# Numbering and gathering the experts' rows two chunks ahead

## The chip, the cores and the metric
The kernel runs on one core of one Trainium2 chip. Times are device microseconds of a whole execution; the numbers below are medians of a few runs, and the profile is of one further execution.

## The reference
Two transformer blocks over 512 tokens of width 1024, all in float32. The first has two layers of pooling and differential attention with a gated feed-forward part. The second has sparse, dilated and memory attention and ends in a mixture of experts; only that last part matters here. For a routed token t, with g its best group of four experts and e one of the two best experts in that group:

```python
# t: (512, 1024); w1, w3: (16, 1024, 512); w2: (16, 512, 1024)
gp = softmax(t @ w_group + b_group);  g_w, g_sel = top_k(gp, 1)
sl = the four logits of group g_sel;   top_p, top_e = top_k(softmax(sl), 2)
top_p = top_p / sum(top_p)
combine[t, expert] = g_w * top_p            # zero for all other experts
for e in range(16):
    hid = silu(t @ w1[e]) * (t @ w3[e])
    out = out + combine[:, e:e + 1] * (hid @ w2[e])
```

The result is added to the residual, and a last normalization follows.

## The kernel before
Before the experts, the normalized rows of the 512 tokens are stored in HBM (xn_rows). Routing decides for each token two experts. The 1024 pairs of token and expert are sorted by expert into slots, in chunks of 128 slots; each chunk belongs to one expert, and a chunk may be partly empty. How many chunks there are is known at run time only (in the profiled execution sixteen, numbered 0 to 15), so the loop over chunks has a register as its bound on each engine: chunk 0 is written out, chunks 1 to the last but one are the loop, and the last chunk is written out again.

For chunk i the engines do the following.

- DVE makes a one-hot tile (`hot`, line 2720) that says which token sits in which slot. TensorE multiplies it with the token numbers (`slot_ids`, line 1331, four small matmuls into bank 5), and DVE turns the result into integer row numbers in `gid` (`row_numbers`, line 2726).
- Pool waits for the row numbers and gathers the 128 rows by an indirect DMA into the single tile `xg` (line 694). Ahead of it stands a product of one element per partition (`ahead`, line 689) and a drain.
- TensorE transposes the rows (`turn_rows`, line 1347); ACT rounds them (`xghi`, line 1864) and DVE subtracts to get the rest (`xglo`, line 2751), so that each float32 product is three products of rounded parts (lines 816 to 818).
- TensorE multiplies the rows with w1 and w3 (`into`, in four steps j = 0 to 3), transposes the hidden values (`turn_hidden`, line 1369) and multiplies them with w2 (`outof`, two steps).
- ACT stores the 128 result rows to HBM (line 1876); after the last chunk Pool gathers them back into the token order (line 712).

An expert's weights are 6 MB in six units of 1 MB. SyncE loads each unit in two DMAs of 512 KB (line 548) as soon as DVE has taken the rest of the unit that had the buffer. There is one buffer for each of the six units, so a unit of the next expert but one can only be loaded when that of the next has been split. Splitting a unit is one ACT instruction (line 1813, the rounded part) and one DVE instruction (line 2600, the rest).

The order within a chunk is written out by hand on each engine. TensorE: `into(i, 0)`, `slot_ids(i + 1)`, `into(i, 1)` to `into(i, 3)`, `turn_rows(i + 1)`, `outof(i - 1)`, `turn_hidden(i)`. DVE: one-hot tile and row numbers for chunk i + 1, the rests of unit 5 of chunk i - 1 and of units 0 to 2 of chunk i + 1, the hidden product (`mh`), `xglo` for chunk i + 1 twice, unit 3 of chunk i + 1, unit 4 of chunk i, and the rest of the hidden rows (`htlo`). ACT has the matching order: unit 5 of chunk i - 1, units 0 and 1 of chunk i + 1, silu, unit 2, `xghi` for chunk i + 1 twice, unit 3, unit 4 of chunk i, the results of chunk i - 1, `hthi`.

The gather of chunk i + 1 may overwrite `xg` because its row numbers can only come after `slot_ids(i + 1)`, which TensorE runs behind `turn_rows(i)`.

Of the kernel before, what the change touches and what calls it, by code (L numbers as in the profile page):

```python
# [9 lines left out]
ALU = mybir.AluOpType  # L10
ACT = mybir.ActivationFunctionType
AX = mybir.AxisListType

P = 128
SEQ = 512
TOK = SEQ // P
D = 1024
# [83 lines left out]
NORM_AT = (0, 0, 0, 0, 1, 2)  # L101
# [47 lines left out]
def build(nc, A, out):  # L149
    with ExitStack() as ctx:  # L150
        def sb(name, shape, dt=F32):
            return ctx.enter_context(nc.sbuf_tensor(name, shape, dt))

        def sem(name):
            return ctx.enter_context(nc.semaphore(name))


        def at(kb, name, shape, dt=F32):
            with ExitStack() as turn:
                if kb:  # L160
                    turn.enter_context(nc.sbuf_tensor("before_" + name, [P, int(kb * 256)], F32))
                return turn.enter_context(nc.sbuf_tensor(name, shape, dt))
# [4 lines left out]
        x = sb("x", [P, TOK, D])  # L167
# [42 lines left out]
        xnl = [at(16, "xn_layer", [P, TOK, D]), at(38, "xn_second", [P, TOK, D]), at(0, "xn_routed", [P, TOK, D])]  # L210
# [81 lines left out]
        ones = at(38.5, "ones", [P, P])  # L292
# [2 lines left out]
        gid = at(39.75, "gid", [P, 1], I32)  # L295
        rank4 = at(39.796875, "rank4", [P, 4])
        rowid = at(39.9375, "rowid", [P, TOK])
        ahead = at(39.96875, "ahead", [P, 1])
        xg = at(40, "xg", [P, D])
        yfin = at(46, "yfin", [P, 2 * TOK, D])  # L300
        rawx = [at(46 + 8 * n, f"rawx{n}", [P, UNIT]) for n in range(3)]
# [101 lines left out]
        s_xn = sem("routed_rows_stored")  # L403
        s_xg = sem("rows_gathered")
        gid_done = sem("row_numbers_done")

        class Ledger:

# [181 lines left out]
        def _(pool):  # L590
            def rows(dst, src, s):
                pool.dma_start(dst, src).then_inc(s, 16)
# [91 lines left out]

            def gather(i):

                pool.wait_ge(gid_done, i + 1)

                pool.tensor_tensor(ahead[:, 0:1], ones[:, 0:1], ones[:, 0:1], ALU.mult)
                pool.drain()  # L690
                gather_rows()

            def gather_rows():
                pool.indirect_dma_start(out=xg[:, :], out_offset=None, in_=xn_rows[:, :],
                                        in_offset=bass.IndirectOffsetOnAxis(ap=gid[:, 0:1], axis=0)).then_inc(s_xg, 16)
# [5 lines left out]
            pool.wait_ge(placed, 1)  # L701
            rows(og[:, :], A["g_final_2"].partition_broadcast(P), s_g)
            last = pool.value_load(ids[0:1, CHUNKS:CHUNKS + 1], min_val=SEQ * 2 // P - 1, max_val=CHUNKS - 2)
            with pool.Fori(0, last) as i:
                gather(i + 1)

            pool.wait_ge(s_y, 16 * last + 32)
            pool.tensor_tensor(ahead[:, 0:1], ones[:, 0:1], ones[:, 0:1], ALU.mult)
            pool.drain()
            for t in range(TOK):  # L710
                for k in range(2):
                    pool.indirect_dma_start(out=yfin[:, 2 * t + k, :], out_offset=None, in_=y_rows[:, :],
# [92 lines left out]
        def _(pe):  # L805
# [513 lines left out]
            for t in range(TOK + 1):  # L1319
                last = nc.tensor.matmul(bank[0][:, 0:(TOK + 1) * EXPERTS], (onesr if t else trir)[:, :],  # L1320
                                        memb[:, TOK - t:2 * TOK + 1 - t, :].rearrange("p t e -> p (t e)"),
                                        start=t == 0, stop=t == TOK)
# [5 lines left out]
            def free(b, n):  # L1328
                pe.wait_ge(bank_free[b], u[b] + n)

            def slot_ids(i):

                pe.wait_ge(hot_done, i + 1)
                if not isinstance(i, int) or i:
                    pe.wait_ge(gid_done, i)
                else:
                    free(5, 0)
                for t in range(TOK):
                    last = nc.tensor.matmul(bank[5][:, 0:2], hot[:, t, :], idr[:, t, :], start=t == 0, stop=t == TOK - 1)
                last.then_inc(bank_full[5], 1)  # L1340

            def turn_rows(i):
                pe.wait_ge(s_xg, 16 * (i + 2))
                for half in range(2):
                    free(2 + half, i)
                    for k in range(4):
                        last = nc.tensor.transpose(bank[2 + half][:, k * P:k * P + P], xg[:, 4 * half + k:D:KT], ident[:, :])  # L1347
                    last.then_inc(bank_full[2 + half], 1)
# [16 lines left out]
            def turn_hidden(i):  # L1365
                free(1, i + 1)
                free(4, i)
                for f in range(4):
                    last = nc.tensor.transpose(bank[4][:, f * P:f * P + P], mh[:, f:HID2:4], ident[:, :])
                last.then_inc(bank_full[4], 1)  # L1370
# [19 lines left out]
            def chunk(i, more_follow=True):  # L1390
                into(i, 0)
                if more_follow:
                    slot_ids(i + 1)
                for j in range(1, 4):
                    into(i, j)
                if more_follow:
                    turn_rows(i + 1)

                if not isinstance(i, int):
                    outof(i - 1)  # L1400
                turn_hidden(i)

            slot_ids(0)
            turn_rows(0)
            chunk(0)
            pe.wait_ge(placed, 1)
            last_chunk = pe.value_load(ids[0:1, CHUNKS:CHUNKS + 1], min_val=SEQ * 2 // P - 1, max_val=CHUNKS - 2)
# [7 lines left out]
        def _(act):  # L1415
# [14 lines left out]

            def square(m, t, ready):
                act.wait_ge(*ready)
                nc.scalar.activation(xnl[NORM_AT[m]][:, t, :] if m is not None else xg[:, :], x[:, t, :], ACT.Square,
                                     scale=D ** -0.5, accum_out=stat[:, 0, t:t + 1]).then_inc(sq_done, 1)
                act.wait_ge(sq_done, c.tick("sq"))
                nc.scalar.activation(stat[:, 1, t:t + 1], stat[:, 0, t:t + 1], ACT.Sqrt, bias=eps[:, 0:1])\
                    .then_inc(root_done, 1)
# [477 lines left out]
        def _(dve):  # L1915
# [674 lines left out]
            def split_expert(i, j, final=False):  # L2590

                if isinstance(i, int):
                    n = j + 1 if i == 0 and j < 4 else 5 + j if j < 4 else 9
                elif j < 4:
                    n = 6 * i + j - 1
                else:
                    n = 6 * i + j + (1 if final else 5)
                dve.wait_ge(hi_done, STATIC_UNITS + n)
                hi, lo = parts(STATIC_UNITS, j)
                v.tensor_tensor(lo, raw_of(STATIC_UNITS, j), hi.bitcast(F32), ALU.subtract).then_inc(split_done, 1)  # L2600
# [117 lines left out]
            def one_hots(i):  # L2718
                at_i = slice(i, i + 1) if isinstance(i, int) else bass.ds(i, 1)
                v.tensor_tensor(hot[:, :, :], slots[:, :].unsqueeze(1).to_broadcast([P, TOK, P]),  # L2720
                                keys[:, :, at_i].to_broadcast([P, TOK, P]), ALU.is_equal).then_inc(hot_done, 1)

            def row_numbers(i):

                full(5, i + 1)
                v.tensor_scalar(gid[:, :], bank[5][:, 0:1], -1.0, 0.0, ALU.add, ALU.max).then_inc(gid_done, 1)
# [20 lines left out]
            def rows_lo(n, k):  # L2747

                dve.wait_ge(nhi_done, N + 2 * n + k + 1)
                at_ = slice(4 * k, 4 * k + 4)  # L2750
                v.tensor_tensor(xglo[:, at_, :].rearrange("p k n -> p (k n)"), bank[2 + k][:, :],
                                xghi[:, at_, :].rearrange("p k n -> p (k n)").bitcast(F32), ALU.subtract)\
                    .then_inc(bank_free[2 + k], 1)

            def chunk(i, more_follow=True):
                first = isinstance(i, int)
                if more_follow:
                    one_hots(i + 1)
                    row_numbers(i + 1)
                if not first:  # L2760
                    split_expert(i - 1, 5)
                if more_follow:
                    for j in range(3):
                        split_expert(i + 1, j)
                done(0, i + 1)
                full(1, i + 1)
                v.tensor_tensor(mh[:, :], bank[1][:, :], msg[:, :], ALU.mult).then_inc(bank_free[1], 1)
                if more_follow:
                    rows_lo(i + 1, 0)
                    rows_lo(i + 1, 1)  # L2770
                    split_expert(i + 1, 3)
                split_expert(i, 4, not more_follow)
                dve.wait_ge(ht_hi, i + 1)
                v.tensor_tensor(htlo[:, :, :].rearrange("p k n -> p (k n)"), bank[4][:, :],
                                hthi[:, :, :].rearrange("p k n -> p (k n)").bitcast(F32), ALU.subtract)\
                    .then_inc(bank_free[4], 1)
# [2 lines left out]
            split_expert(0, 3)  # L2779
            rows_lo(0, 0)  # L2780
            rows_lo(0, 1)
            chunk(0)
            dve.wait_ge(placed, 1)
            last_chunk = v.value_load(ids[0:1, CHUNKS:CHUNKS + 1], min_val=SEQ * 2 // P - 1, max_val=CHUNKS - 2)
# [52 lines left out]
```

## Time and profile before

| | us |
|---|---|
| median of 3 runs | 2818.22 (2817.06 to 2818.96) |
| profiled execution, its own time | 2821.26 |
| span of that execution, first to last instruction | 2819.4 |
| PE busy in the span | 2615.2 (93%) |
| DVE busy | 1486.1 (53%) |
| ACT busy | 1085.5 (39%) |
| POOL busy | 131.7 (5%) |

The experts' chunks fill about the last 430 us of the span. In a group of the page, `x128` counts the instructions, then come busy microseconds and the mean nanoseconds of one, and behind the second bar the time in which the engine was idle just before them, with what ended it. In a timeline row the first number is the start from the beginning of the span, the second the length of the (merged) instructions, and in brackets stands the idle time ahead of them. In a row of windows the engines stand in the order PE, PEld, DVE, ACT, POOL, each with its busy time and number of instructions, and then PE's granted clock as a share of full speed, the mean busy share of the sixteen DMA engines and what they moved in GB/s.

### The profile page before, as it was taken

The page shows a single profiled execution, that of the slowest core. Times are in us where ns is not written, and L with a number is a line of the kernel's source. Part 1 is how long each engine was busy: PE and PEld are TensorE (multiplying, and loading weights), DVE is VectorE, ACT ScalarE, POOL GpSimd, SP SyncE. Part 2 cuts the span into 40 slices and gives each one's busy share as a digit, 9 for nine tenths or more (in the row PEclk, how much of TensorE's full clock was granted, in tenths as well). Part 3 has the DMA queues.
Part 4 walks back from the last instruction along what each step waited for, and adds up shares of the span by engine and source line. Part 5 has one row for each costly group of instructions (what it writes and reads, how often), then busy time and mean ns, then how long its engine had stood idle before and what let it go on. Part 6 is the DMA issues. An engine that isn't in the chain of part 4 may idle for free.

```text
span 2819.4 us, 32379 instructions
## 1 busy us (share of the span) xinstructions
PE 2615.2 (93%) x12030; PEld 2142.5 (76%) x12030; DVE 1486.1 (53%) x2352; ACT 1085.5 (39%) x1762; POOL 131.7 (5%) x151
## 2 busy tenths in 40 slices
PE   7999989999999999999999999999999995877885
PEld 5777877888877778888888787788867884666664
DVE  5445554444464466634444636566544454766765
ACT  5445333222244543432222333433333223655653
POOL 1000000000000000000000000200000010111111
PEclk9999999999999999999999899999999997989987
DMA  5212443323222123342322212121122242878784
GB/s 171 83 60 68 161 142 98 101 90 103 90 89 76 60 68 98 119 141 92 101 90 93 75 60 96 55 75 60 46 64 98 79 149 112 290 281 296 282 287 165
DMA packets 154359, 335.74 MB, mean 119 GB/s; under 512 B 12562, under 2 KB 59794, under 8 KB 153616
## 3 DMA queue, kind: packets, MB, share of 16 engines
q1 hardware_dynamic: 142496, 287.62, 30.6%
q0 software_dynamic: 9456, 38.33, 4.1%
q10 hardware_dynamic: 2304, 8.39, 0.7%
q8 instruction: 67, 1.10, 0.2%
q14 instruction: 36, 0.29, 0.0%
HBM read 318.51 MB, written 23.10 MB: 121 GB/s over the span
## 4 chain that ended last, share of the span: by engine, by line
PE 72%; issue 15%; DVE 6%; ACT 4%; DMA 2%; POOLq 1%; POOL 0%; SPq 0%; ACTq 0%; DVEq 0%
PE bank L816 21%; PE bank L818 20%; PE bank L817 20%; PE bank L1154 2%; DVE wlo L1932 2%; ACT whi L1419 2%; PE bank L1181 2%; PE bank L974 1%; POOLq L690 1%; PE bank L998 1%; DMA raw<-in_w_out 1%; PE bank L838 1%; PE bank L1168 1%; DMA x<-in_x 1%; ACT p L1712 1%
## 5 line engine op out<-in xcount | busy, mean ns | idle before, releaser
L1932 DVE TENSOR_TENSOR wlo<-raw,whi 128x2048 fp32r<-128x2048 f32 (+2 forms) x177 | 399.3, 2258 | 546.2 <-ACT whi L1419 545.7
L816 PE MATMUL bank<-whi,nThi 128*128 128x512 f32 (+1 forms) x1408 | 586.8, 417 | 10.2 <-DVE wlo L1932 9.6
L1419 ACT ACTIVATE whi<-raw 128x2048 fp32r<-128x2048 f32 (+2 forms) x177 | 333.6, 1888 | 608.5 <-PE bank L818 583.8
L818 PE MATMUL bank<-whi,nTlo 128*128 128x512 f32 (+1 forms) x1408 | 557.2, 396 | 0.0
L817 PE MATMUL bank<-wlo,nThi 128*128 128x512 f32 (+1 forms) x1408 | 555.9, 395 | 0.0
L816 PEld LDWEIGHTS bank<-whi,nThi 128*128 128x128 f32 x1408 | 280.1, 199 | 81.9 <-issue 23.9
L816 PE MATMUL bank<-nThi,whi 128*128 128x512 f32 x864 | 341.5, 395 | 0.7 <-DVE nTlo L1960 0.7
L818 PE MATMUL bank<-nThi,wlo 128*128 128x512 f32 x864 | 338.1, 391 | 0.0
L817 PE MATMUL bank<-nTlo,whi 128*128 128x512 f32 x864 | 337.9, 391 | 0.0
L818 PEld LDWEIGHTS bank<-whi,nTlo 128*128 128x128 f32 x1408 | 279.4, 198 | 56.6
L817 PEld LDWEIGHTS bank<-wlo,nThi 128*128 128x128 f32 x1408 | 281.0, 200 | 46.0
L816 PEld LDWEIGHTS bank<-nThi,whi 128*128 128x128 f32 x864 | 163.2, 189 | 35.4 <-issue 1.5
L818 PEld LDWEIGHTS bank<-nThi,wlo 128*128 128x128 f32 x864 | 163.2, 189 | 34.4
L817 PEld LDWEIGHTS bank<-nTlo,whi 128*128 128x128 f32 x864 | 163.3, 189 | 33.3
L816 PE MATMUL bank<-whi,hhi 128*128 128x512 f32 x352 | 138.8, 394 | 11.0 <-issue 11.0
L1990 DVE TENSOR_TENSOR x<-bank,x 128x512 f32<-128x512 f32 x176 | 115.5, 686 | 53.6 <-PE bank L818 52.6
L817 PE MATMUL bank<-wlo,hhi 128*128 128x512 f32 x352 | 138.2, 392 | 0.0
L818 PE MATMUL bank<-whi,hlo 128*128 128x512 f32 x352 | 138.1, 392 | 0.0
L2600 DVE TENSOR_TENSOR wlo<-raw,whi 128x2048 fp32r<-128x2048 f32 x48 | 109.9, 2290 | 21.1 <-ACT whi L1813 21.1
L1813 ACT ACTIVATE whi<-raw 128x2048 fp32r<-128x2048 f32 x48 | 92.0, 1916 | 49.2 <-PE bank L818 49.1
L1347 PE MATMUL bank<-ident,xg 128*128 128x128 f32 x128 | 27.4, 383 | 78.6 <-DMA xg<-xn_rows,gid 78.6
L1976 DVE TENSOR_TENSOR hf<-bank,sg 128x512 f32<-128x512 f32 x44 | 30.4, 691 | 132.3 <-PE bank L818 132.3
(413 smaller groups left out, 3815.0 us busy)
## 6 DMA issues: line engine op xcount, KB each, us to landing
raw<-in_w_in SPq DMA_DIRECT2D x144, 512.0 KB, 4.6
rawx<-in_w SPq DMA_DIRECT2D x96, 512.0 KB, 4.9
raw<-in_w SPq DMA_DIRECT2D x96, 512.0 KB, 7.6
raw<-in_w_ffn_in SPq DMA_DIRECT2D x88, 512.0 KB, 4.5
raw<-in_w_ffn_out SPq DMA_DIRECT2D x44, 512.0 KB, 4.0
raw<-in_w_out SPq DMA_DIRECT2D x24, 512.0 KB, 4.8
raw<-in_w_gate SPq DMA_DIRECT2D x24, 512.0 KB, 4.3
y_rows<-ysb ACTq DMA_DIRECT2D x16, 512.0 KB, 3.3
```

The source lines that it names most:

```text
L690: pool.drain()
L816: nc.tensor.matmul(o, lh, rh, start=first, stop=False)
L817: nc.tensor.matmul(o, lh, rl, start=False, stop=False)
L818: return nc.tensor.matmul(o, ll, rh, start=False, stop=last)
L1154: last = nc.tensor.matmul(bank[b][:, a * w:a * w + w], queries(kind, h0 + a * heads_by(kind), i), keys2(kind, h0 + a * heads_by(kind), k0, ...
L1181: last = nc.tensor.matmul(bank[7][:, a * vw:a * vw + vw], pt2[:, a * w + kb * P:a * w + kb * P + P], values_of(kind, h0 + a * heads_by(kin ...
L1419: return nc.scalar.activation(whi[:, s, 0:width], raw[:, s, 0:width], ACT.Copy)
L1813: nc.scalar.activation(parts(STATIC_UNITS, j)[0], raw_of(STATIC_UNITS, j), ACT.Copy).then_inc(hi_done, 1)
L1932: return v.tensor_tensor(wlo[:, s, 0:width], raw[:, s, 0:width], whi[:, s, 0:width].bitcast(F32), ALU.subtract)
L1976: v.tensor_tensor(hf[:, j, :], bank[2 + j][:, :], sg[:, j, :], ALU.mult)\
L1990: v.tensor_tensor(xs, bank[b][:, :], xs, ALU.add).then_inc(bank_free[b], 1)
L2600: v.tensor_tensor(lo, raw_of(STATIC_UNITS, j), hi.bitcast(F32), ALU.subtract).then_inc(split_done, 1)
```

## The change
The row numbers of the chunks are made two chunks ahead instead of one. Ahead of chunk 0 the one-hot tile, the small matmuls and the row numbers of chunk 1 are made as well, and its gather is begun; in chunk i those of chunk i + 2 follow. On DVE the one-hot tile stays first in the chunk, and the row numbers are moved behind `xglo` for chunk i + 1, so that the gather of chunk i + 2 starts when chunk i + 1's rows have been transposed and `xg` is free. One gather more than there are chunks is made, and Pool waits for it at the end. Pool's product and drain are replaced by a semaphore increment that nobody waits for. ACT's scratch output of the last norm's squares moves from `xg` to a tile of its own.

```diff
--- before.py
+++ after.py
@@ -295,7 +295,7 @@
         gid = at(39.75, "gid", [P, 1], I32)
         rank4 = at(39.796875, "rank4", [P, 4])
         rowid = at(39.9375, "rowid", [P, TOK])
-        ahead = at(39.96875, "ahead", [P, 1])
+        squares = at(0, "squares", [P, D])
         xg = at(40, "xg", [P, D])
         yfin = at(46, "yfin", [P, 2 * TOK, D])
         rawx = [at(46 + 8 * n, f"rawx{n}", [P, UNIT]) for n in range(3)]
@@ -403,6 +403,7 @@
         s_xn = sem("routed_rows_stored")
         s_xg = sem("rows_gathered")
         gid_done = sem("row_numbers_done")
+        gathers_begun = sem("gathers_begun")
 
         class Ledger:
 
@@ -684,10 +685,9 @@
 
             def gather(i):
 
+
                 pool.wait_ge(gid_done, i + 1)
-
-                pool.tensor_tensor(ahead[:, 0:1], ones[:, 0:1], ones[:, 0:1], ALU.mult)
-                pool.drain()
+                pool.sem_inc(gathers_begun, 1)
                 gather_rows()
 
             def gather_rows():
@@ -701,12 +701,14 @@
             pool.wait_ge(placed, 1)
             rows(og[:, :], A["g_final_2"].partition_broadcast(P), s_g)
             last = pool.value_load(ids[0:1, CHUNKS:CHUNKS + 1], min_val=SEQ * 2 // P - 1, max_val=CHUNKS - 2)
+            gather(1)
             with pool.Fori(0, last) as i:
-                gather(i + 1)
-
+                gather(i + 2)
+
+            pool.wait_ge(s_xg, 16 * last + 48)
+            pool.sem_inc(gathers_begun, 1)
             pool.wait_ge(s_y, 16 * last + 32)
-            pool.tensor_tensor(ahead[:, 0:1], ones[:, 0:1], ones[:, 0:1], ALU.mult)
-            pool.drain()
+            pool.sem_inc(gathers_begun, 1)
             for t in range(TOK):
                 for k in range(2):
                     pool.indirect_dma_start(out=yfin[:, 2 * t + k, :], out_offset=None, in_=y_rows[:, :],
@@ -1390,7 +1392,7 @@
             def chunk(i, more_follow=True):
                 into(i, 0)
                 if more_follow:
-                    slot_ids(i + 1)
+                    slot_ids(i + 2)
                 for j in range(1, 4):
                     into(i, j)
                 if more_follow:
@@ -1402,6 +1404,7 @@
 
             slot_ids(0)
             turn_rows(0)
+            slot_ids(1)
             chunk(0)
             pe.wait_ge(placed, 1)
             last_chunk = pe.value_load(ids[0:1, CHUNKS:CHUNKS + 1], min_val=SEQ * 2 // P - 1, max_val=CHUNKS - 2)
@@ -1430,7 +1433,7 @@
 
             def square(m, t, ready):
                 act.wait_ge(*ready)
-                nc.scalar.activation(xnl[NORM_AT[m]][:, t, :] if m is not None else xg[:, :], x[:, t, :], ACT.Square,
+                nc.scalar.activation(xnl[NORM_AT[m]][:, t, :] if m is not None else squares[:, :], x[:, t, :], ACT.Square,
                                      scale=D ** -0.5, accum_out=stat[:, 0, t:t + 1]).then_inc(sq_done, 1)
                 act.wait_ge(sq_done, c.tick("sq"))
                 nc.scalar.activation(stat[:, 1, t:t + 1], stat[:, 0, t:t + 1], ACT.Sqrt, bias=eps[:, 0:1])\
@@ -2755,8 +2758,7 @@
             def chunk(i, more_follow=True):
                 first = isinstance(i, int)
                 if more_follow:
-                    one_hots(i + 1)
-                    row_numbers(i + 1)
+                    one_hots(i + 2)
                 if not first:
                     split_expert(i - 1, 5)
                 if more_follow:
@@ -2768,6 +2770,7 @@
                 if more_follow:
                     rows_lo(i + 1, 0)
                     rows_lo(i + 1, 1)
+                    row_numbers(i + 2)
                     split_expert(i + 1, 3)
                 split_expert(i, 4, not more_follow)
                 dve.wait_ge(ht_hi, i + 1)
@@ -2779,6 +2782,8 @@
             split_expert(0, 3)
             rows_lo(0, 0)
             rows_lo(0, 1)
+            one_hots(1)
+            row_numbers(1)
             chunk(0)
             dve.wait_ge(placed, 1)
             last_chunk = v.value_load(ids[0:1, CHUNKS:CHUNKS + 1], min_val=SEQ * 2 // P - 1, max_val=CHUNKS - 2)
```

## Rows read from the trace of the kernel before
**Rows 1.** the page's group of the transposes of gathered rows (columns: see the profile's section)
```profile
L1347 PE MATMUL bank<-ident,xg 128*128 128x128 f32 x128 | 27.4, 383 | 78.6 <-DMA xg<-xn_rows,gid 78.6
```

**Rows 2.** timeline of PE: start us, us, instruction, idle before it and its releaser
```profile
2406.24 0.75 PE L1369 MATMUL bank<-ident,mh 128*128 128x128 f32 x4 [2.39 <-DVE mh L2767]
...
2426.27 1.16 PE L1347 MATMUL bank<-ident,xg 128*128 128x128 f32 x8 [3.88 <-DMA xg<-xn_rows,gid]
...
2434.33 0.63 PE L1369 MATMUL bank<-ident,mh 128*128 128x128 f32 x4
...
2528.03 1.97 PE L1347 MATMUL bank<-ident,xg 128*128 128x128 f32 x8 [4.97 <-DMA xg<-xn_rows,gid]
...
2741.55 0.63 PE L1369 MATMUL bank<-ident,mh 128*128 128x128 f32 x4
...
2754.93 1.16 PE L1347 MATMUL bank<-ident,xg 128*128 128x128 f32 x8 [0.99 <-DMA xg<-xn_rows,gid]
...
2761.40 0.63 PE L1369 MATMUL bank<-ident,mh 128*128 128x128 f32 x4
```

**Rows 3.** windows from gather to gather (last, sum of 13), then DMA over all 13
```profile
2724.90:2749.00 24.10, 20.46 (x90) 16.42 (x89) 17.03 (x13) 14.49 (x13) 4.40 (x3) 0.93 0.84 306
sum 331.56, PE 270.00 PEld 218.31 DVE 221.49 ACT 188.47 POOL 56.95; mean PE 20.77 PEld 16.79 DVE 17.04 ACT 14.50 POOL 4.38
...
DMA packets 26226, 95.50 MB, mean 288 GB/s; under 512 B 2914, under 2 KB 2914, under 8 KB 26225
...
q1 hardware_dynamic: 22481, 81.86, 70.3%
q0 software_dynamic: 1872, 6.82, 5.7%
q10 hardware_dynamic: 1872, 6.82, 5.1%
...
raw<-in_w SPq DMA_DIRECT2D x78, 512.0 KB, 7.6
```

**Rows 4.** windows of 1.5 us in one chunk (last three: PEclk, DMA share, GB/s)
```profile
2508.65:2510.15 1.50, 1.50 (x8) 1.27 (x7) 0.81 (x2) 1.50 (x2) 0.00 (x0) 1.00 0.00 0
...
2526.65:2528.15 1.50, 0.12 (x1) 0.13 (x2) 0.00 (x0) 0.00 (x0) 0.00 (x0) 0.50 1.03 412
```

**Rows 5.** timeline of POOL in one chunk
```profile
2515.02 2.23 POOL L689 TENSOR_TENSOR ahead<-ones 128x1 f32<-128x1 f32 x1 [20.00 <-DVE gid L2726]
...
2518.08 2.15 POOL L694 DMA_INDIRECT xg<-xn_rows,gid  x1 [0.84 <-issue]
```

**Rows 6.** timelines of ACT and DVE: unit 0 of one chunk, gathered rows of the last
```profile
2540.70 1.90 ACT L1813 ACTIVATE whi<-raw 128x2048 fp32r<-128x2048 f32 x1
...
2543.42 2.28 DVE L2600 TENSOR_TENSOR wlo<-raw,whi 128x2048 fp32r<-128x2048 f32 x1
...
2756.30 1.29 DVE L2751 TENSOR_TENSOR xglo<-bank,xghi 128x512 fp32r<-128x512 f32 x2 [0.21 <-ACT xghi L1864]
```

**Rows 7.** the first gather: timelines of POOL and PE, then lines 689, 690, 694
```profile
2369.06 0.58 POOL L689 TENSOR_TENSOR ahead<-ones 128x1 f32<-128x1 f32 x1 [12.35 <-DVE gid L2726]
2378.54 0.99 POOL L694 DMA_INDIRECT xg<-xn_rows,gid  x1 [8.90 <-issue]
...
2386.09 1.97 PE L1347 MATMUL bank<-ident,xg 128*128 128x128 f32 x8 [17.44 <-DMA xg<-xn_rows,gid]
...
L689 POOLq MODIFY_POOL_CONFIG  x2: 57/57/57, 2356.7 to 2356.7; - x2
...
L690 POOLq DRAIN  x16: 465/2397/8767, 2369.0 to 2745.9; - x16
...
DMA to landing us min/median/max: 3.9/9.3/10.4
```

**Rows 8.** timelines of PE and DVE ahead of chunk 0
```profile
2367.63 1.01 PE L1339 MATMUL bank<-idr,hot 128*128 128x2 f32 x4 [5.01 <-DVE hot L2720]
...
2389.33 0.68 DVE L2720 TENSOR_TENSOR hot<-slots,keys 128x512 fp32r<-128x512 f32 x1
```

## The prediction
> **What bounds the kernel now.** I read the page's groups first, then waits, PE's timeline and the windows of the last 430 us, where the sixteen chunks of routed rows run. Of PE's groups only one has a large idle time ahead of it that a DMA ends: the transposes of the gathered rows, 78.6 us in 15 stalls [rows 1]. The first stall is 17.4 us [rows 7], so 14 share 61.2 us.
>
> The chunk loop is best measured from one transposition of the hidden rows (L1369) to the next. From chunk 1's to chunk 13's it takes 2741.55 - 2434.33 = 307.2 us for 12 chunks, 25.6 each; chunk 14 takes 19.85 [rows 2]. Chunk 14 shows what PE needs: its gather ends after a wait of only 0.99 us, so 19.85 - 0.99 = 18.9 us of work. The others carry on average (61.2 - 3.9 - 1.0)/12 = 4.7 us of stall, and 2 us more that are the stall's echo: PEclk is 0.50 (1.2 GHz of 2.4) at the end of a stall [rows 4], and the eight transposes behind it take 1.97 us where those behind the 0.99 us wait take 1.16 [rows 2].
>
> Why the gather is late: Pool's one-element product starts at 2515.02, once the row numbers are there, and lasts 2.23 us, the gather is issued at 2518.08 [rows 5] and lands 9.3 us later in the median [rows 7]; PE has run out of other work 4.97 us before its transposes at 2528.03 [rows 2].
>
> **Part 1: numbers two chunks ahead, gather begun one chunk early.** Nothing of PE's or DVE's work per chunk changes: one hot tile, one set of four small matmuls, one row-number instruction, one gather, each for chunk i+2 in place of i+1. On DVE the row numbers move behind the subtractions for chunk i+1's rows (xglo). In chunk 14 those end at 2756.30 + 1.29 = 2757.6 [rows 6], 2.7 us after the transposes start; with 0.2 for the numbers and some 0.8 of Pool's issue the gather for the next chunk but one is issued 3.7 us after a turn. It then has 18.9 - 3.7 = 15.2 us until PE wants it, against 9.3 (median) and 10.4 at most [rows 7]. So the stall goes, cover 5 us, and with it the low clock behind it. DVE also loses its wait for the small matmuls, now done long before. No new wait arises there: the bank's earlier reader ran a chunk before.
>
> What is late next? Candidates per chunk: PE 18.9; DVE 221.49/13 = 17.0 busy, ACT less [rows 3]; and the DMA engines. Thirteen chunks move 95.50 MB, 7.35 MB each, and the queues' shares 70.3 + 5.7 + 5.1 = 81.1% of 331.56 us are 20.7 us of all sixteen engines per chunk [rows 3]. That is more than PE's 18.9. Only idle DMA time (a window with 0.00 [rows 4]) hides it today. If packets keep their present durations, DMA falls behind PE by 1.8 us a chunk, 23 us in thirteen. The ring absorbs a part. Unit 0 is read by ACT from 2540.70 and is free when DVE's subtraction ends at 2543.42 + 2.28 = 2545.7, 5.0 us later [rows 6]; its successor must be there one period after that first read, so it has the period less 5.0, 13.9 us at 18.9. Landing takes 7.6 [rows 3], which leaves 6.3. ACT itself may be some 3 us late, since xglo ends 4.4 us before PE's next chunk starts (2757.6 to 2762.0) [rows 2, 6]. Some 9 us of 23 are absorbed, 14/13 = 1.1 us a chunk stay: period 18.9 + 1.1 = **20.0 us**. That asks for 7.35/20.0 = 367 GB/s over a chunk. No whole chunk shows that, the best has 306 [rows 3], but short full windows show up to 412 [rows 4]. Ends: 18.9 (7.35 MB at 412 need only 17.8) and, if the DMA share can't rise over the 0.84 of the best loaded chunk, that chunk's 24.1 [rows 3]. I take 20.0, nearer the low end, as the idle DMA windows are there only because the buffers are freed late in a stalled chunk.
>
> Sum: chunk 1 (28.1 us, its clock is low from an earlier wait that stays) loses its 3.88 stall: -3.9. Chunks 2 to 14 take 307.2 + 19.85 = 327.1 and would take 13 x 20.0 = 260: -67.1.
>
> **Part 2: a semaphore instruction for Pool's product and drain.** Inside the loop its 2.2 us now lie under 5 us of cover: nothing. At the first gather they don't. There the drain is the longest of sixteen (8767 ns against a median of 2397), two MODIFY_POOL_CONFIG of the product's line stand before it, and the gather is issued 8.90 us after the product, elsewhere 0.84 [rows 5, 7]. The product is Pool's only instruction of its kind, so I read these 8.9 us as the price of bringing its code in, and they go with it. The gather would be issued at 2369.06 + 0.84 = 2369.9 [rows 5, 7] in place of 2378.5. It would also be ahead of the weight loads, and I give it the shortest landing seen, 3.9 us [rows 7]: rows at 2373.8 plus a little for DVE, which is still splitting, say 2374.2 against 2386.1: -11.9. Bounds: nothing (the code is fetched for another reason) to -12.3.
>
> The Trainium skill ("GPSIMD Engine Reference", Instruction dispatch) says that the first call of a freshly loaded kernel on that engine pays about 6 us that no instruction shows. By that price the saving would be about 6 us and not 8.9, and the total 3 us smaller. The trace's drain is longer than the page's figure, and I keep the trace's.
>
> **Part 3: the work added once.** Between the first turn and chunk 0 PE now waits for a second hot tile (0.68) and does four small matmuls at the low clock (1.01 for four) [rows 8]: +1.7. Behind them in PE's queue is chunk 0's first product, which waited for xglo anyway. One more gather, of 128 times row 0, runs at the end beside the last chunks' matmuls, when the weight loads are over; Pool's wait for the stored results ends tens of us later. ACT's scratch in another place costs nothing. The last drain, under 0.5 us, I leave out; the stores still end last.
>
> Total: -3.9 - 67.1 - 11.9 + 1.7 = -81.2. The profiled execution took 2821.26 us, so 2740.1; the median shown is 3.0 below that execution: **2737 us**.
>
> **Rivals.**
> (a) DMA sets the pace entirely and the ring absorbs nothing: 20.7 us a chunk, 13 x 0.7 = 9 later: 2746; with packets slowed a little more by the crowd (21.5), 2757. For: 20.7 against 18.9 [rows 3]. Against: full windows at 412 GB/s. The Trainium skill ("HBM Reference", Specifications) gives a core 358 GB/s as its share, though more when it streams alone; by the share a chunk would take 20.5 us, an estimate from that page, and the time be 2744. The window at 412 already exceeds it.
> (b) PE sets the pace, 18.9: 13 x 1.1 = 14 sooner, 2723. For: chunk 14 already does it, but with the least loads beside it.
> (c) The 8.9 us at the first gather stay: +11.5, 2749.
> (d) DMA can't be filled over 0.84: 13 x 24.1 = 313; 53 later, 2790.
> (e) Slower: the gather itself becomes late. It now travels beside full weight loads and results being stored. It decides when it takes longer than the period less 3.7 us; to lose against today's mean of 25.2 it must take over 21.5 us in every chunk. At 24 us the period is 27.7, 13 x 2.5 = 33 more than now, less the 14 of the other parts: 2837. The maximum of 10.4 [rows 7] speaks against it.
> (f) The gather doesn't start earlier in fact (held for xg's last reader): only the start is gained, 2808.
>
> **How the numbers follow.** Forecast 0.50 (own range 2729 to 2745), (a) 0.18, (b) 0.16, (c) 0.09, (d) 0.03, (e) 0.02, (f) 0.02. 2720 to 2758 holds forecast, (a), (b) and (c), with the tails of (a) and (b) outside. A difference below 0.2% (5.6 us) can't be told from none here. All but (e) are faster by more: 0.97; 0.01 for no change; slower 0.02.
>
> **What would show it.** Right: no idle time of note before L1347 in chunks 2 to 14, its transposes 1.16 us, L1369 to L1369 about 20 us, DMA share of such a chunk near 1, Pool's first gather issued about 1 us after the row numbers, no MODIFY_POOL_CONFIG. Waits of ACT for landed weights would show DMA as the next bound, (a); their absence and 18.9 us (b). A first stall that still has some 17 us shows (c), an idle DMA in a chunk of 24 us (d).

## The result, and the profile after

The changed kernel takes 2718.6 us (median of 4 runs, 2714.44 to 2720.14) against 2818.6 for the kernel before: ratio 0.9642, 95% interval 0.9625 to 0.9659, 100 us less. That is 18 us below the forecast of 2737 and 1.4 us below the lower end of the stated range (2720 to 2758). The profiled execution took 2714.44 us with a span of 2712.6.

The stretches of both profiled executions, from the small matmuls of chunk 0 (L1339 before, L1341 after) over the hidden rows' transposes (L1369, L1371) to the end of the span, with the forecast of each:

| stretch | before | after | difference | forecast |
|---|---|---|---|---|
| small matmuls to first turn of rows | 18.46 | 6.27 | -12.2 | -11.9 |
| first turn to chunk 0's hidden rows | 20.15 | 22.17 | +2.0 | +1.7 |
| chunk 1 | 28.09 | 22.04 | -6.1 | -3.9 |
| chunks 2 to 14 | 327.1 | 241.9 | -85.2 | -67.1 |
| rest | 58.0 | 57.5 | -0.5 | 0 |
| sum | 451.8 | 349.9 | -101.9 | -81.2 |

Each entry is a difference of two start times, as 2655.13 - 2413.22 = 241.9. What lies ahead of these matmuls is 4.9 us shorter in the profiled execution after (2367.63 against 2362.74), and the change doesn't touch it: in a repeat of the changed kernel they start at 2367.95. So 4.9 of the 106.8 us between the two profiled executions are not the change's. The 101.9 us of the table are what to set beside the 100 us of the medians.

TensorE's timeline of the changed kernel, in the same form as [rows 2] and [rows 7]:

```profile
2362.74 1.01 PE L1341 MATMUL bank<-idr,hot 128*128 128x2 f32 x4 [5.01 <-DVE hot L2723]
2369.01 1.97 PE L1349 MATMUL bank<-ident,xg 128*128 128x128 f32 x8 [5.26 <-DMA xg<-xn_rows,gid]
2373.15 1.01 PE L1341 MATMUL bank<-idr,hot 128*128 128x2 f32 x4 [2.17 <-DVE hot L2723]
...
2391.18 0.75 PE L1371 MATMUL bank<-ident,mh 128*128 128x128 f32 x4 [2.39 <-DVE mh L2769]
...
2406.86 1.04 PE L1349 MATMUL bank<-ident,xg 128*128 128x128 f32 x8
...
2413.22 0.63 PE L1371 MATMUL bank<-ident,mh 128*128 128x128 f32 x4
...
2537.18 1.04 PE L1349 MATMUL bank<-ident,xg 128*128 128x128 f32 x8
...
2543.53 0.63 PE L1371 MATMUL bank<-ident,mh 128*128 128x128 f32 x4
...
2655.13 0.63 PE L1371 MATMUL bank<-ident,mh 128*128 128x128 f32 x4
```

Only the first turn still waits for a gather, 5.26 us where [rows 7] had 17.44. The turn at 2537.18 has no wait and takes 1.04 us, where the one at 2528.03 in [rows 2] waited 4.97 and took 1.97.

Windows of the changed kernel from hidden rows to hidden rows, one chunk, the last, and the sum of thirteen, in the form of [rows 3], and the DMA queues over the same 241.9 us:

```profile
2524.93:2543.53 18.60, 18.50 (x89) 15.25 (x88) 16.73 (x13) 14.42 (x12) 2.30 (x2) 1.00 1.02 396
...
2636.53:2655.13 18.60, 18.50 (x89) 15.26 (x88) 16.73 (x13) 14.42 (x12) 2.29 (x2) 1.00 0.66 254
sum 241.91, PE 240.53 PEld 198.39 DVE 217.51 ACT 187.47 POOL 29.69; mean PE 18.50 PEld 15.26 DVE 16.73 ACT 14.42 POOL 2.28
...
q1 hardware_dynamic: 21650, 78.80, 82.7%
...
rawx<-in_w SPq DMA_DIRECT2D x77, 512.0 KB, 7.6
raw<-in_w SPq DMA_DIRECT2D x72, 512.0 KB, 6.6
xg<-xn_rows,gid POOLq DMA_INDIRECT x14, 9.6
```

PE is busy 18.50 of 18.60 us of a chunk at full clock. The last window has the same length as the others at a DMA share of 0.66, where they have 1.02, so it isn't the DMA that sets the length. Weights land in 6.6 us (median, 7.6 in [rows 3]) in the one kind of buffer, `raw`. In the other, `rawx`, they take 7.6 us where the kernel before has 4.9. The trace shows no wait of ACT for weights in these chunks, so neither matters to the pace.

Pool's timeline around the first gathers of the changed kernel, and one of the loop (the gather at 2350.80 is one ahead of the row numbers that both kernels make; 2364.82 is that of chunk 0):

```profile
2350.80 1.01 POOL L694 DMA_INDIRECT xg<-xn_rows,gid  x1 [3.21 <-DMA xn_rows<-xn_routed]
2364.82 0.98 POOL L694 DMA_INDIRECT xg<-xn_rows,gid  x1 [13.00 <-DVE gid L2729]
...
2375.17 0.96 POOL L694 DMA_INDIRECT xg<-xn_rows,gid  x1 [8.22 <-DVE gid L2729]
...
2522.93 2.31 POOL L694 DMA_INDIRECT xg<-xn_rows,gid  x1 [16.31 <-DVE gid L2729]
```

The gather of chunk 0 is issued 2.1 us behind the start of the small matmuls (2362.74), where [rows 7] and [rows 8] show 10.9 (2367.63 to 2378.54); the 8.90 us of issue are gone. The gather issued at 2522.93 is wanted at 2537.18, 14.25 us later, and takes 9.6 us in the median: 4.6 us to spare.

### The profile page after: what moved, and what is told of

Read it like the earlier page. It is cut to its first block, busy times and chain, and to the rows that moved or that the text cites. A ratio compares the mean times of both kernels' runs of the same rounds, so it can differ in the third digit from the quotient of the medians.

```text
span 2712.6 us, 32374 instructions
## 1 busy us (share of the span) xinstructions
PE 2581.2 (95%) x12034; PEld 2121.1 (78%) x12034; DVE 1483.1 (55%) x2354; ACT 1084.4 (40%) x1762; POOL 102.8 (4%) x135
## 4 chain that ended last, share of the span: by engine, by line
PE 85%; DVE 7%; ACT 4%; DMA 2%; issue 2%; POOL 0%; SPq 0%; ACTq 0%; DVEq 0%; POOLq 0%
PE bank L818 25%; PE bank L820 24%; PE bank L819 24%; PE bank L1156 2%; DVE wlo L1935 2%; ACT whi L1422 2%; PE bank L1183 2%; PE bank L976 1%; PE bank L1000 1%; DMA raw<-in_w_out 1%; PE bank L840 1%; PE bank L1170 1%; ACT p L1715 1%; DVE win L2150 1%; PE bank L901 0%
## 5 line engine op out<-in xcount | busy, mean ns | idle before, releaser
L818 PEld LDWEIGHTS bank<-whi,hhi 128*128 128x128 f32 x352 | 67.2, 191 | 25.7 <-issue 11.8
```

Of the source, the lines that this page charges most:

```text
L818: nc.tensor.matmul(o, lh, rh, start=first, stop=False)
```

## The experiments

There are two questions on the gain itself: what the first product of Pool cost, and how much of the stall each half of the change takes away. Two theories are on the missed size. E: the 20.7 us of DMA time a chunk were no demand, but packets that took longer in queues that kept running dry. R: they were a demand, and the buffers covered it.

**The two halves by themselves.** The two runs of the halves stood beside a repeat of the changed kernel:

> The changed kernel once more, as the measure for the others on the same chip: 2718.6 us, ratio 0.964.

2717.3 us, ratio 0.9630 (0.9614 to 0.9646).

The change without the semaphore instruction:

```diff
                 pool.wait_ge(gid_done, i + 1)
-                pool.sem_inc(gathers_begun, 1)
+                pool.tensor_tensor(ahead[:, 0:1], ones[:, 0:1], ones[:, 0:1], ALU.mult)
+                pool.drain()
                 gather_rows()
```

> The changed kernel with Pool's one-element product and drain back ahead of each gather. Theory 1: the first product pays about 9 us for its code, and this is all: the first gather is issued some 9 us later and then lands behind weight loads, so its stall grows from 5.3 to about 17 us; the chunks keep 18.6 us each. Total 2730. Theory 2 (the product costs in each chunk too, by holding up VectorE or the gather): 18.6 grows, 1.3 us of total for each 0.1 us of a chunk, at the 2.2 us of the product up to 2755. Theory 3 (the 8.9 us had another cause than the product's code): 2719 to 2720.

Measured 2727.0 us, ratio 0.9665 (0.9649 to 0.9681), 9.7 more than the changed kernel. The first stall is 17.83 us where the repeat has 5.33, and the chunks 2 to 14 stay at 18.6 each, as theory 1 has it. TensorE's first turn in this kernel, then Pool at the opening gather and at one of the loop, and line 692's drains:

```profile
2385.43 1.97 PE L1351 MATMUL bank<-ident,xg 128*128 128x128 f32 x8 [17.83 <-DMA xg<-xn_rows,gid]
...
2368.01 0.58 POOL L691 TENSOR_TENSOR ahead<-ones 128x1 f32<-128x1 f32 x1 [12.33 <-DVE gid L2731]
2377.48 0.99 POOL L696 DMA_INDIRECT xg<-xn_rows,gid  x1 [8.89 <-issue]
...
2427.29 2.24 POOL L691 TENSOR_TENSOR ahead<-ones 128x1 f32<-128x1 f32 x1 [12.89 <-DVE gid L2731]
2430.37 2.18 POOL L696 DMA_INDIRECT xg<-xn_rows,gid  x1 [0.83 <-issue]
...
L692 POOLq DRAIN  x17: 837/2413/8759, 2368.0 to 2669.1; - x17
```

The 8.89 us return with the product; its 2.24 us in the loop are there again too, and cost nothing, since the gather is not awaited.

The semaphore instruction alone, in the kernel before (the same replacement in the other direction, and once more ahead of the last gathers):

> The kernel before with only Pool's product and drain replaced by the semaphore instruction. Theory 1: 12 us at the first gather; and each later gather is issued 2.2 to 2.5 us sooner and lands as much sooner: 13 x 2.3 = 30 us, together 42, 2776; if the shorter stall also keeps TensorE's clock up, up to 2 us a chunk more, down to 2750. Theory 2 (the landing is set by the weight loads in flight, not by the issue): only the 12 us, 2806. Theory 3 (the 8.9 us had another cause): 2788.

Measured 2756.8 us, ratio 0.9773 (0.9757 to 0.9789): 65 us of the 105 that the whole change brings on this chip (2822.2 to 2717.3), as theory 1 has it with its addition on the clock. Fourteen turns wait, 31.0 us in all. Without the first one's 5.3 the other thirteen wait 2.0 us each, where the fourteen of the kernel before waited 61.2/14 = 4.4. The first row below has these waits (us in all, number); the windows show what one of them costs (same columns as above):

```profile
PE bank L1345: 31.0, 14
...
2478.35:2497.34 18.99, 18.80 (x90) 15.19 (x88) 16.83 (x13) 14.42 (x12) 2.28 (x1) 1.00 0.95 349
2497.34:2519.82 22.48, 20.37 (x90) 16.38 (x88) 16.96 (x13) 14.48 (x12) 2.29 (x1) 0.92 0.96 356
2519.82:2540.75 20.93, 18.79 (x90) 15.19 (x89) 16.91 (x13) 14.42 (x12) 2.28 (x1) 1.00 0.92 344
```

TensorE waits 2.01 us in the chunk from 2497.34 and 2.04 in that from 2519.82. In the second the granted clock stays at 1.00 and the chunk is 2.3 us longer than 18.6. In the first the mean clock is 0.92, PE is busy 1.6 us longer for the same matmuls, and the chunk is 3.9 us longer. So a stall of 2 us costs 2.3 or 3.9 us, by whether the granted clock falls.

The two halves bring 65 and 95 us alone and 105 together, so for the most part they take away the same stall. Beside the row numbers the semaphore instruction is worth only 10 us, at the start; beside the semaphore instruction the row numbers are worth 40.

**What the 8.9 us are.** One more product and drain behind Pool's memsets, where Pool waits some 34 us anyway:

```diff
             pool.memset(gid[:, :], 0).then_inc(ones_done, 1)
+            pool.wait_ge(ones_done, 2)
+            pool.tensor_tensor(ahead[:, 0:1], ones[:, 0:1], ones[:, 0:1], ALU.mult)
+            pool.drain()
```

> The kernel before with one more product and drain on Pool, right behind the two memsets, where Pool then waits some 34 us for the first normalized rows. Theory 1 (8.9 us are the first product's code): the configuration instructions and the long drain move there, the first gather is issued under 1 us after its product, lands before the weight loads, and the first stall shrinks from 17.4 to about 5.9 us; the chunks stay at 25.2 us on average. Total 12 less than before, ratio 0.996. Theory 2 (the gather's own code has to be brought back after each first product): the long gap comes up at the gather that only warms up, or stays where it was.

Measured 2810.5 us, ratio 0.9960 (0.9943 to 0.9977): 8 us less where 12 were expected, and the interval (6.5 to 16 us less) holds both. The new line 681 and the old product of the first gather, in lines by source and in Pool's timeline, then TensorE's small matmuls and first turn:

```profile
L681 POOLq DRAIN  x1: 12549/12549/12549, 2309.6 to 2309.6; - x1
...
L680 POOLq MODIFY_POOL_CONFIG  x2: 70/70/70, 2309.4 to 2309.4; - x2
...
2370.02 0.57 POOL L692 TENSOR_TENSOR ahead<-ones 128x1 f32<-128x1 f32 x1 [12.52 <-DVE gid L2729]
2371.79 0.98 POOL L697 DMA_INDIRECT xg<-xn_rows,gid  x1 [1.20 <-issue]
...
2368.59 1.01 PE L1342 MATMUL bank<-idr,hot 128*128 128x2 f32 x4 [5.01 <-DVE hot L2723]
2376.10 1.97 PE L1350 MATMUL bank<-ident,xg 128*128 128x128 f32 x8 [6.50 <-DMA xg<-xn_rows,gid]
```

The configuration instructions and the long drain (12.5 us there) have moved to the first product, the gap ahead of the first gather is 1.20 us, and the first stall 6.5 us. From the small matmuls to the first turn it is 7.5 us in place of 18.46. That is theory 1: the price belongs to the first product of its kind, wherever it stands. That the time is spent bringing in code is the reading of it; no run shows what the engine does in the drain.

**Why the gather was late.** The kernel before, with three quarters of each weight load of the loop left out:

```diff
-                    sp.dma_start(dst, w[e, :, k + k0:k + k0 + nk // 2, :]).then_inc(full, 16)
+                    src = w[e, :, k + k0:k + k0 + nk // 2, :]
+                    if not isinstance(e, int):
+                        dst, src = dst[:, 0:1, 0:256], src[:, 0:1, 0:256]
+                    sp.dma_start(dst, src).then_inc(full, 16)
```

> The kernel before with three quarters of each weight load of the loop left out. Theory 1 (the gather is late because it shares the DMA engines with the weight loads): it lands 4 to 5 us after its issue in place of 9.3, so before TensorE wants it; no stall in the chunks, full clock, 18.6 to 19 us a chunk, total about 2738. Theory 2 (Pool's own chain, product, drain and descriptors, is what takes the time): landing stays over 8 us and a stall of about 4 us stays.

One run: 2739.0 us. Its line of the gather, and TensorE's waits in the turns of rows (us in all, number):

```profile
DMA to landing us min/median/max: 4.0/5.5/6.0
...
PE bank L1350: 23.1, 15
```

The gathers land in 5.5 us (median; 9.3 before). Without the first one's 14.1 us the fourteen stalls are 0.6 us each in place of 4.4, and the chunk takes 19.5. That is theory 1 but for a remainder that it didn't expect: with the product ahead of it the gather is 0.6 us late even at a landing of 5.5. Some 4 us of the 9.3 came with the company of the weight loads. Pool's product came on top of them, ahead of the issue. As the gather was late anyway, each microsecond of either was waited for, so taking away either shortens the stall: the loads to 0.6 us, the product to 2.0.

**How far the DMA engines are from their bound.** The changed kernel, less work for TensorE and VectorE, whole loads (shown for w1 and w3; the same for w2):

```diff
-                    last = product(bank[b][:, :], xghi[:, k, :], xglo[:, k, :], hi[...], lo[...], k == 0, k == KT - 1)
+                    nc.tensor.matmul(bank[b][:, :], xghi[:, k, :], hi[...], start=k == 0, stop=False)
+                    last = nc.tensor.matmul(bank[b][:, :], xglo[:, k, :], hi[...], start=False, stop=k == KT - 1)
...
-                v.tensor_tensor(lo, raw_of(STATIC_UNITS, j), hi.bitcast(F32), ALU.subtract).then_inc(split_done, 1)
+                v.tensor_tensor(lo[:, 0:1024], raw_of(STATIC_UNITS, j)[:, 0:1024], hi.bitcast(F32)[:, 0:1024],
+                                ALU.subtract).then_inc(split_done, 1)
```

> The changed kernel with less work for TensorE and VectorE in the experts: each product of the experts leaves out its third term (the rest of the weights times the rounded rows), 48 matmuls a chunk in place of 72 (5.5 us less), and VectorE's subtraction covers half of each unit (6 x 1.1 us less). The loads are whole. What is left bound is the DMA. Theory E (the 20.7 us of DMA time a chunk were stretched by queues that kept running dry; at full flow 7.35 MB at 410 to 420 GB/s): 17.5 to 17.9 us a chunk, with ScalarE waiting for landed weights, 10 to 14 us less than the changed kernel. Theory R (the DMA work is more than 18.6 us, and the buffers covered it over thirteen chunks): 19 to 20.7 us a chunk, slower than the changed kernel though it does less. Theory N (DMA is far from its bound): down to ScalarE's work, some 15 us a chunk, 45 us less.

Measured 2690.1 us, ratio 0.9538 (0.9514 to 0.9563). From chunk 2's hidden rows to chunk 14's it takes 2638.48 - 2426.34 = 212.1 us, 17.7 a chunk. These two rows of TensorE, its DMA over 180 us of these chunks, and the longest waits there that end with a landing:

```profile
2426.34 0.63 PE L1372 MATMUL bank<-ident,mh 128*128 128x128 f32 x4
...
2638.48 0.75 PE L1372 MATMUL bank<-ident,mh 128*128 128x128 f32 x4
...
DMA packets 20360, 74.14 MB, mean 412 GB/s; under 512 B 2262, under 2 KB 2262, under 8 KB 20360
...
q1 hardware_dynamic: 17480, 63.65, 88.3%
...
raw<-in_w SPq DMA_DIRECT2D x61, 512.0 KB, 12.3
...
ACT whi L1817 <- DMA raw<-in_w: 17.6, 10, 2.7
```

Now the DMA does set the pace: 412 GB/s without a pause, landing takes 12.3 us in place of 6.6, and ACT waits for weights once a chunk. The period is theory E's and refutes R, by which it would be 19 or more. The total is some 26 us below the changed kernel (0.9538 against 0.9630), not 10 to 14: the stretches around these chunks have less work too, chunk 1 alone 16.2 us in place of 22.0. Two rows show how much the time per MB differs. In the kernel before, the weights' queue took 70.3% of 331.56 us for 81.86 MB [rows 3], 2.85 us of all engines per MB; here it takes 88.3% of 180 us for 63.65 MB, 2.50. That queues running dry are the reason for the difference is a reading; the runs show only that it goes when the flow is full.

As the control, the same with half of each load of the loop left out:

```diff
+                    if not isinstance(e, int):
+                        dst, src = dst[:, 0:1, 0:512], src[:, 0:1, 0:512]
```

> The kernel with less TensorE and VectorE work once more, now also with half of each weight load of the loop left out (the loaded pieces are 2 KB a row). It shows whether the run with whole loads was bound by the DMA. If it was: the chunk falls to ScalarE's own work, 14.4 us busy, say 15 to 15.5 us. If that run was bound by the engines, the same period as there.

One run: 2668.1 us, and the same twelve chunks take 2615.34 - 2420.56 = 194.8 us, 16.2 a chunk:

```profile
2420.56 0.63 PE L1375 MATMUL bank<-ident,mh 128*128 128x128 f32 x4
...
2615.34 0.63 PE L1375 MATMUL bank<-ident,mh 128*128 128x128 f32 x4
```

The expected 15 to 15.5 was too low, but the period falls below the 17.7 with whole loads, and nothing waits for weights: the run with whole loads was bound by the DMA.

**How much room the gather has.** The changed kernel with the row numbers at the end of DVE's chunk:

```diff
                     rows_lo(i + 1, 1)
-                    row_numbers(i + 2)
                     split_expert(i + 1, 3)
...
                     .then_inc(bank_free[4], 1)
+                if more_follow:
+                    row_numbers(i + 2)
```

> The changed kernel with the row numbers of chunk i+2 moved on VectorE from behind the rows' subtractions to the end of its chunk, behind the hidden rows' subtraction. That is 5.7 us later (2546.3 in place of 2540.6 in the changed kernel's trace), so the gather is issued at 9.4 us behind the start of the turn. Theory (the gather had 15.2 us and needs 9.6, so some 5 us to spare): it lands about 1 us after TensorE wants it, a stall of 0 to 3 us in each chunk, 19 to 21 us a chunk, total 2723 to 2750. Rival (in the changed kernel the landing is stretched by full DMA queues to whatever time there is): it lands in less time when issued later, no stall, 18.6 us a chunk, total as the changed kernel, 2717.

Measured 2720.5 us, ratio 0.9643 (0.9627 to 0.9660). The chunks from 2 on take 18.7 us and wait for no gather; only that of chunk 2 is late, by 1.51 us. The theory's stall didn't come, for the most part not for the rival's reason. Pool in this kernel, and line 694 over all gathers:

```profile
2533.34 0.95 POOL L694 DMA_INDIRECT xg<-xn_rows,gid  x1 [17.73 <-DVE gid L2729]
...
L694 POOL DMA_INDIRECT xg<-xn_rows,gid x18: 932/944/2407, 2353.7 to 2664.0; - x18
...
DMA to landing us min/median/max: 4.2/7.5/9.9
```

Issued here, the gather's own instruction takes 0.95 us where it took 2.30 in the changed kernel, and of the 2.1 us by which it lands sooner (7.5 against 9.6) 1.35 are that. The other 0.75 are unexplained and may be the rival's. It had 2542.01 - 2533.34 = 8.7 us and needed 7.5, so 1.2 us were left after a move of 5.6.

**What is left at the start.** Two runs bear on the added 2.0 us and on the low clock around chunk 0. In the first the second hot tile and its matmuls are moved ahead of the first turn, into the wait for the gather:

```diff
             slot_ids(0)
-            turn_rows(0)
             slot_ids(1)
+            turn_rows(0)
...
             v.tensor_copy(ids[:, :], efl[:, :]).then_inc(placed, 1)
+            dve.wait_ge(bank_full[5], u[5] + 1)
+            one_hots(1)
```

> The changed kernel, with the one-hot tile and the small matmuls of chunk 1 moved into the time in which TensorE and VectorE wait for the first gathered rows. Theory: the 2.0 us that the change added ahead of chunk 0 (2.17 us of TensorE's idle time ends with the one-hot tile, and the four matmuls take 1.01 there) go: first turn of rows to first turn of hidden rows 20.2 us in place of 22.2, the whole 2 us less than the changed kernel, which only the trace can show. Rival: they were hidden behind the subtraction of the rows anyway, and the stretch stays at 22.2.

Measured 2717.5 us, as the repeat's 2717.3. The stretch from first turn to chunk 0's hidden rows is 21.1 us in place of 22.05, and from chunk 0's small matmuls to there 27.9 in place of 28.4: half a microsecond of the two that were expected, below what the total can show. The added work was in part covered by the subtraction of the rows, for which the same product still waits 1.67 us here. And of the 1.3 us that are gained ahead of this product, 0.5 are lost as the first turn comes later.

The second run has, on top of it, matmuls that only keep TensorE busy in its waits ahead of chunk 0 and ahead of its hidden rows:

```diff
+            def keep_busy(n):
+                for _ in range(n):
+                    nc.tensor.matmul(bank[6][:, 0:P], onesr[:, :], trir[:, :], start=True, stop=True)
```

> The changed kernel with the early second one-hot tile, and TensorE's waits ahead of chunk 0 and ahead of its hidden rows filled with small matmuls into a bank that nobody reads (24, 14, 14 and 30 of 128x128), to see what the waits cost beyond themselves by the lower granted clock. Theory: chunk 0's first 12 matmuls start one each 0.43 us at 1.2 GHz and 0.23 at 2.4, and the same comes again in chunk 1 behind the 2.4 us wait, so with the clock up both stretches become some 2.5 us shorter: chunk 1 goes from 22.0 to about 19.5 us, the whole 3 to 5 us less than the changed kernel. Rival: small matmuls don't raise the clock, or the time is then lost waiting for VectorE, and both stretches stay or grow.

Measured 2718.6 us, ratio 0.9634 (0.9618 to 0.9650): no gain, as the rival had it. The fillers are more than the first wait: the first turn now comes 9.8 us behind the small matmuls, without a wait, in place of 6.3. So although chunk 0's first products run at full clock, the stretch to its hidden rows is 29.0 us where the repeat has 28.4. These transposes now come without a wait, but chunk 1 takes 22.9 us, not 19.5. TensorE's small matmuls and first turn, three short windows of chunk 1, its whole window, and TensorE's wait in it:

```profile
2366.41 0.98 PE L1341 MATMUL bank<-idr,hot 128*128 128x2 f32 x4 [5.06 <-issue]
...
2376.25 1.94 PE L1349 MATMUL bank<-ident,xg 128*128 128x128 f32 x8
...
2395.39:2398.00 2.61, 2.61 (x14) 2.11 (x14) 2.61 (x4) 2.55 (x3) 0.95 (x1) 1.00 0.88 301
2398.00:2401.00 3.00, 1.13 (x5) 0.59 (x4) 3.00 (x4) 2.83 (x2) 0.85 (x1) 1.00 0.78 216
2401.00:2404.00 3.00, 2.43 (x9) 2.07 (x10) 3.00 (x3) 0.08 (x1) 0.00 (x0) 0.72 0.99 393
...
2395.39:2418.29 22.90, 20.46 (x90) 16.56 (x90) 19.68 (x16) 15.08 (x12) 3.78 (x2) 0.93 0.93 335
...
2401.57 0.60 PE L1341 MATMUL bank<-idr,hot 128*128 128x2 f32 x4 [2.44 <-DVE hot L2733]
```

VectorE has 19.7 us of work between the two marks in this chunk, in sixteen instructions where the later ones have thirteen (20.4 in seventeen in the changed kernel's chunk 1), and TensorE waits 2.44 us for its hot tile. The clock is up at the start of the chunk (1.00, where the changed kernel's first 2.8 us have 0.74), but what this gained was lost in that wait, and behind it the clock fell (0.72). With fewer fillers ahead of the first turn the run might have kept what it lost there; that was not tried.

## Why the prediction was wrong

The bottleneck, the place and the direction were right, and four of the five stretches came within 2.2 us of their forecast. The largest, chunks 2 to 14, was off by 18 us, and with it the time fell out of the range.

- **The stall.** Right: no turn in chunks 2 to 14 waits. The gather is issued 4.4 us behind a turn (18.6 - 14.25), not 3.7, and with 14.25 us for a landing of 9.6 it has 4.6 us to spare, as "cover 5 us" says. That it can be issued 5.6 us later without a stall in these chunks is because it then lands sooner.
- **Pool's first product.** Right in size, -12.2 against -11.9, and in that the price goes with the first product: the experiment that moves it takes the configuration instructions along. The Trainium skill ("GPSIMD Engine Reference", Instruction dispatch) puts the load of a freshly loaded kernel at about 6 us. The drains here are 8.8 and 12.5 us and the gap 8.9, so the trace was the better measure.
- **The work added once.** Right in size: +2.0 against +1.7. But only half a microsecond of it comes back when the work is moved into the wait.
- **The period of the chunks: the step that failed.** "7.35 MB each ... are 20.7 us of all sixteen engines per chunk", and from it 1.1 us a chunk that stays after the ring has absorbed its part. The 20.7 us were read as work to be done. They were the time that packets were under way, and for the same MB that isn't fixed: 2.85 us per MB before, 2.54 in the changed kernel (82.7% of 241.9 us for 78.80 MB), 2.50 when the queues never run dry. The demand is 17.7 us, measured with less work on TensorE and VectorE, and lies under TensorE's 18.6. The 1.1 us should have been 0; 13 x 1.1 = 14 us. The bound that the prediction itself gave from the full window (7.35 MB at 412 GB/s, 17.8 us) was the right figure, and rival (b), the pace set by PE, came true, below its 2723.
- **PE's own need** was put at 18.9 and is 18.6: chunk 14, from which it was read, had a wait of 0.99 us, and even there the transposes took 1.16 us against 1.04 without a wait [rows 2]; where the rest of the 0.3 lay isn't traced. Another 13 x 0.3 = 4 us.
- **Chunk 1** got -3.9 for its stall but not the echo that the prediction counts for the others. From the turn to the hidden rows it took 8.06 us (2426.27 to 2434.33, [rows 2]) and takes 6.36 (2406.86 to 2413.22); that is 1.7 of the missing 2.2.
- **The rate of the DMA.** The changed kernel moves 368 to 410 GB/s in each of its chunks 2 to 13, and the run with less engine work 412 over 180 us. The 358 GB/s of the Trainium skill ("HBM Reference", Specifications) are a share and not the limit of one core that streams alone, for which the same section has about 425. By the share the chunk would have been 20.5 us, an estimate from that page; none of chunks 2 to 14 was.

These add up: 14 + 4 + 2.2 + 0.3 of the first and 0.5 of the last stretch, less 0.3 for the work added once, are the 20.7 us between -81.2 and -101.9.

## What to carry to other kernels

The busy share of DMA engines is not a demand: to see whether a faster kernel will run into them, divide the bytes by the best rate of a full window, and take the share only as the upper end. A late transfer on the way to the critical engine can cost more than its wait, where the granted clock falls behind the wait: 2.3 or 3.9 us for a wait of 2.0 here. The half of the change that takes 2.2 us off Pool's chain in each chunk, and 8.9 once, brought 65 of 105 us. And two cures of one stall don't add: ask what each brings alone.

## What the runs showed of the hardware

- The first tensor product on GpSimd in this kernel costs a drain of 8.8 us (12.5 where it stood early), with two MODIFY_POOL_CONFIG ahead of it, and a gather behind it waits. Memsets and DMA instructions had run on the engine before it. The kernels without such a product issue the gather without that gap.
- Pool's gather instruction takes 2.30 us when it starts in a DVE subtraction of two SBUF tiles of 2.29 us, 1.15 in the run where these subtractions take 1.23, and 0.95 where it starts in a pause of DVE. The one-element product takes 2.23 us beside such a subtraction [rows 5] and 0.18 in a pause of DVE:

```profile
2532.68 1.22 DVE L2604 TENSOR_TENSOR nThi<-rawx,nThi 128x1024 fp32r<-128x1024 f32 x1
2533.55 1.15 POOL L694 DMA_INDIRECT xg<-xn_rows,gid  x1 [16.65 <-DVE gid L2731]
...
2394.95 0.18 POOL L689 TENSOR_TENSOR ahead<-ones 128x1 f32<-128x1 f32 x1 [14.80 <-DVE gid L2726]
```

The first two rows are of the run with halved subtractions, the third is of the kernel before. The Trainium skill ("SBUF — State Buffer", Who interferes with whom) says that a VectorE instruction with two SBUF inputs contends with a GpSimd instruction that reads SBUF. The products fit it; that it is what lengthens the gather's instruction was not tried by itself.
- A stall of the same length, 2.0 us, sometimes lowers the granted clock and sometimes doesn't: chunks with it took 20.9 or 22.5 us. What decides between the two stays open.
- A core alone moved 412 GB/s between HBM and SBUF over 180 us while TensorE, VectorE and ScalarE worked; 63.65 of the 74.14 MB were weights.
